# Expert blocks as two halves of 32 tokens, expert weights loaded in pairs, expert 1 always second

## The chip, the core and the metric

The kernel runs on one core of one Trainium2 chip. The metric is device time in microseconds (us) of one execution, from the first to the last instruction and what lies around them. The core has TensorE (matrix products, PE in the rows; its loads of the stationary operand are PEld), VectorE (DVE), ScalarE (ACT), GpSimd (POOL), SyncE (SP, which only issues transfers here) and 16 DMA engines, which all queues share.

## The reference, cut to what matters

One step of a model with one layer: 512 latent and 128 context tokens of 1024 channels go through two token mixers and a gated residual, and then through a mixture of 16 experts, to which the change belongs. All values are 32-bit floats.

```
h      = rmsnorm(x) * (1 + scale2) + shift2            # 640 x 1024
scores = sigmoid(h @ router_w)                         # 640 x 16
each token: the best of 4 groups, in it the best 2 experts, weights normed to 1
y[t]   = sum over its 2 experts e of  wts * (silu(h[t] @ w_gate[e]) * (h[t] @ w_up[e])) @ w_down[e]
out    = rmsnorm(x + gate2 * y)
```

w_gate, w_up and w_down of an expert are 1024 x 1024 each, 12.58 MB in all. The 1280 pairs of token and expert fall on the experts as the reference routes the inputs: 61, 56, 33, 58, 85, 65, 108, 88, 204, 49, 134, 209, 39, 26, 36, 29 for experts 0 to 15. In blocks of 64 tokens that makes 28 blocks: four for experts 8 and 11, three for 10, two for 4, 5, 6 and 7, one for each of the others.

## The kernel before, in words

Up to about 720 us the mixers run, then routing, then the expert phase up to about 1407 us, then the final sums and norms. The change is in the last three.

**Routing.** VectorE turns the scores (`logit_in`) into ranks, places and row numbers (L1525 to L1618). `dest_ready` says which row of the buffer `x_sorted` each token goes to, and GpSimd then scatters the 640 rows twice by ten indirect transfers (L678). `route_ready` comes later, with the integers that the loops read: the expert of each block, the first block of each expert, the order of the experts. That order is a fixed rule: expert 0 first, then by token counts the largest, the smallest, the second largest, the second smallest, and so on. So before it is 0, 11, 13, 8, 15, 10, 2, 6, 14, 7, 12, 4, 9, 5, 1, 3. Expert 0 needs no scatter: TensorE picks its tokens from `h2` by a 0/1 matrix (`pick0`, L2255) as soon as their places are known.

**A block.** The 64 tokens lie as 64 stationary columns (`x_blk_t`), so two products share TensorE's columns side by side (partitions 0 to 63 and 64 to 127 of the output). `gates(s)` multiplies them with piece s of gate and up weights, s = 0 to 7: the first four pieces finish the first 512 hidden columns, the last four the others. ScalarE takes silu, VectorE the product (L1669), TensorE transposes it by the identity (`turn_act`, L2242), ScalarE copies it to `act_t`. `down(f)`, f = 0 to 7, multiplies with w_down, and in between TensorE transposes the next block's tokens (`turn_x`, L2226), which ScalarE copies (L955). Every weight piece is used once in a block. VectorE copies the result to `y_blk` (L1690). ScalarE's queue loads the tokens of the block after next (`load_x`) and stores `y_blk` to `y_sorted`, each as two transfers of 64 rows x 512 columns, spread over 64 partitions.

**Weights.** SyncE issues all weight transfers in order, in pieces of 512 KB (`w_slot`: 24 pieces are one expert). For each expert: first the ten staged pieces (gate and up of s = 0 to 4) into the buffers `stage`, as soon as each is free (L536); then `load_rest`: the other six gate and up pieces as the last block of the expert before frees their slots (`gu_done`, L546 and L548), and the eight w_down pieces as that block's downs free theirs (`down_done`, L557). GpSimd copies the staged pieces into the slots (L692) once the last block of the expert before has used them. The last expert is not staged: all its pieces go straight into the slots. For the second expert SyncE waits for `route_ready`, issues five staged pieces, waits for the scatter, loads its tokens, and issues the other five (L559 to L572).

**The end.** The last two blocks do not go through `y_sorted`. After the last down, TensorE transposes ten 0/1 weight matrices (`pick`, L2315), ScalarE copies them, and TensorE adds the two blocks' rows to the tokens (L2325).

## Time and profile before

| | |
|---|---|
| median of 3 runs | 1444.61 us (1433.77 to 1446.91) |
| profiled execution | 1438.59 us, of it the span 1436.8 us |
| busy in the span | PE 1337.9 us (93%), DVE 414.1 us (29%), ACT 263.3 us (18%), POOL 235.1 us (16%) |
| mean granted TensorE clock | 0.969 |
| DMA | 322.30 MB, mean 224 GB/s |
| chain that ended last | PE 72%, DMA 13%, DVE 5% of the span |

The shares are averages over a mixer part and an expert part with different limits, so the expert part is read from windows between the starts of its blocks. A multiplication of 32-bit floats stands in the trace as two MATMUL records and two LDWEIGHTS records. Records of products that run side by side overlap, so a group's busy time is less than its count times its mean.

### The profile page before, as it was taken

How to read it: one execution, taken by the hardware profiler on the slowest of the kernel's cores; microseconds unless marked ns; L12 is line 12 of the kernel's file. 1: busy time of each engine (PE TensorE's matmuls, PEld its weight loads, DVE VectorE, ACT ScalarE, POOL GpSimd, SP SyncE). 2: the span in 40 equal slices, each digit the busy share in tenths (PEclk: the TensorE clock that was granted, in tenths of full speed). 3: DMA queues.
4: the chain of work that ended last, by engine and by line, in shares of the span. 5: the costliest groups of instructions: out<-in, count | busy, mean ns of one | idle time of the engine just before them, and what ended most of it. 6: DMA issues, size and time to landing. Idle time of an engine off the chain costs nothing.

```text
span 1436.8 us, 25808 instructions
## 1 busy us (share of the span) xinstructions
PE 1337.9 (93%) x10155; PEld 837.8 (58%) x10156; DVE 414.1 (29%) x886; ACT 263.3 (18%) x401; POOL 235.1 (16%) x285
## 2 busy tenths in 40 slices
PE   5899999977999999999958999999999999999975
PEld 3688778756676677764434455555555555454532
DVE  4692870375622210113362000000000000000065
ACT  3305002243125000001111111111111111111102
POOL 0033403200000000000023022012022222223310
PEclk9899999998999999999979999999999999999997
DMA  7459632345430412514088619819949999999993
GB/s 303 150 130 391 149 71 68 80 148 194 148 131 3 177 44 78 215 39 167 15 336 343 257 44 383 340 29 350 393 151 398 379 403 381 404 379 397 383 401 122
DMA packets 92365, 322.30 MB, mean 224 GB/s; under 512 B 12000, under 2 KB 12384, under 8 KB 91536
## 3 DMA queue, kind: packets, MB, share of 16 engines
q1 hardware_dynamic: 72304, 268.77, 49.5%
q0 software_dynamic: 11216, 38.41, 8.7%
q10 hardware_dynamic: 8784, 14.24, 3.2%
q8 instruction: 46, 0.75, 0.2%
q14 instruction: 15, 0.12, 0.0%
HBM read 286.18 MB, written 33.10 MB: 222 GB/s over the span
## 4 chain that ended last, share of the span: by engine, by line
PE 72%; DMA 13%; DVE 5%; issue 3%; SPq 3%; ACT 2%; POOL 0%; POOLq 0%; DVEq 0%; ACTq 0%
PE ps L2236 18%; PE ps L1771 11%; PE ps L2247 10%; PE ps L1759 9%; DMA expert_w<-in_w_down 9%; PE ps L2150 5%; PE ps L2199 5%; SPq L557 3%; PE ps L1863 2%; PE ps L1946 2%; DMA expert_w<-in_w_up 2%; PE ps L2242 1%; DMA x_sorted<-h,router_ints 1%; PE ps L1832 1%; PE ps L2226 1%
## 5 line engine op out<-in xcount | busy, mean ns | idle before, releaser
L2236 PE MATMUL ps<-expert_w,x_block_t 128*64 128x256 f32 x3584 | 403.8, 382 | 15.1 <-issue 6.5
L2236 PEld LDWEIGHTS ps<-expert_w,x_block_t 128*64 128x64 f32 x3584 | 256.0, 137 | 163.1 <-issue 31.5
L2247 PE MATMUL ps<-expert_w,act_t 128*64 128x512 f32 x896 | 213.9, 604 | 3.6 <-DMA expert_w<-in_w_down 2.6
L1771 PE MATMUL ps<-h_t,weight_ring 128*128 128x320 f32 x640 | 178.4, 435 | 0.0
L1771 PEld LDWEIGHTS ps<-h_t,weight_ring 128*128 128x128 f32 x640 | 121.5, 191 | 50.9 <-issue 2.8
L1759 PE MATMUL ps<-h_t,weight_ring 128*128 128x320 f32 x512 | 145.4, 447 | 2.8 <-ACT h_t L749 2.8
L1669 DVE TENSOR_TENSOR activations<-silu_tmp,ps 128x256 f32<-128x256 f32 x56 | 23.6, 421 | 375.9 <-ACT silu_tmp L967 375.9
L1759 PEld LDWEIGHTS ps<-h_t,weight_ring 128*128 128x128 f32 x512 | 100.1, 197 | 45.2 <-issue 6.9
L2247 PEld LDWEIGHTS ps<-expert_w,act_t 128*64 128x64 f32 x896 | 57.8, 136 | 103.1 <-issue 78.2
L692 POOL COPY expert_w<-staged 128x1024 f32<-128x1024 f32 x42 | 43.9, 1044 | 414.5 <-PE ps L2236 269.0
L1690 DVE COPY y_block<-ps 128x512 f32<-128x512 f32 x25 | 17.3, 692 | 188.7 <-PE ps L2247 188.7
L2199 PE MATMUL ps<-w_out_sb,merged 128*128 128x512 f32 x160 | 70.3, 595 | 0.0
L967 ACT ACTIVATE silu_tmp<-ps 128x256 f32<-128x256 f32 x56 | 21.6, 385 | 244.6 <-PE ps L2236 236.4
L692 POOL COPY expert_w<-gathered 128x1024 f32<-128x1024 f32 x56 | 57.9, 1043 | 14.9 <-DMA gathered<-in_w_gate 11.5
L967 ACT ACT_TABLE_LOAD x27 | 34.6, 1283 | 132.2 <-issue 132.2
L2199 PEld LDWEIGHTS ps<-w_out_sb,merged 128*128 128x128 f32 x160 | 29.8, 190 | 35.3 <-issue 35.3
L723 ACT ACTIVATE gates<-ps 128x640 f32<-128x640 f32 x16 | 11.3, 704 | 162.8 <-PE ps L1771 162.8
L970 ACT ACTIVATE act_t<-ps 128x256 f32<-128x256 f32 x56 | 21.5, 384 | 100.6 <-PE ps L2242 100.6
L2150 PE MATMUL ps<-y_s,weight_ring 128*128 128x320 f32 x128 | 37.5, 448 | 0.0
L1863 PEld LDWEIGHTS ps<-weight_ring,h_t 128*128 128x128 f32 x320 | 35.9, 192 | 0.2
L1863 PE MATMUL ps<-weight_ring,h_t 128*128 128x128 f32 x320 | 35.9, 275 | 0.0
L2150 PE MATMUL ps<-y_hg,weight_ring 128*128 128x320 f32 x128 | 35.8, 432 | 0.0
(362 smaller groups left out, 1224.2 us busy)
## 6 DMA issues: line engine op xcount, KB each, us to landing
expert_w<-in_w_down SPq DMA_DIRECT2D x128, 512.0 KB, 13.2
weight_ring<-in_stream SPq DMA_DIRECT2D x98, 512.0 KB, 4.9
expert_w<-in_w_gate SPq DMA_DIRECT2D x58, 512.0 KB, 11.8
expert_w<-in_w_up SPq DMA_DIRECT2D x58, 512.0 KB, 12.8
staged<-in_w_gate SPq DMA_DIRECT2D x28, 512.0 KB, 14.0
gathered<-in_w_gate SPq DMA_DIRECT2D x28, 512.0 KB, 16.0
gathered<-in_w_up SPq DMA_DIRECT2D x28, 512.0 KB, 16.5
x_sorted<-zero POOLq DMA_DIRECT2D x18, 512.0 KB, 13.8
```

Source lines behind the costliest of these rows:

```text
L557: sp.dma_start(w_slot[3 * f + 2][:, :, :], w_down[bass.ds(e, 1), f, :, :, :] .rearrange("a p k c -> p (a k) c")).then_inc(dn_in[f], 16)
L692: nc.gpsimd.tensor_copy(w_slot[3 * f + s % 2][:, :, :].rearrange("p k c -> p (k c)"), stage[s])\
L967: nc.scalar.activation(silu[:, a, :], ps[:, 2 * a, 0:256], ACT.Silu).then_inc(silu_ready, 1)
L1669: vec.tensor_tensor(acts[:, a, :], silu[:, a, :], ps[:, 2 * a + 1, 0:256], ALU.mult).then_inc(prod_ready, 1)
L1759: last = mm(pair(job)[:, a, :], w[:, k, :], h_t[:, k, a * HALF:(a + 1) * HALF], start=(k == 0), stop=(k == KD - 1))
L1771: last = mm(pair(job)[:, a, :], w[:, k, :], h_t[:, k, a * HALF:(a + 1) * HALF], start=(k == 0), stop=(k == KD - 1))
L1863: last = mm(pair_flat(job)[:, 0, m * P:(m + 1) * P], h_t[:, k, c * P:(c + 1) * P], ring[:, slots[m], k, :], start=(k == 0), stop=(k == KD ...
L1946: last = mm(pair(job)[:, g2, i * NB + lo:i * NB + hi], lhs, rhs, start=False, stop=(i == 3 and ri == 1 and lo > 0), skip_group_check=True)
L2150: last = mm(bank(job)[:, 0:HALF], br[:, 4 * w + k, :], y[:, k, a * HALF:(a + 1) * HALF], start=(k == 0), stop=(k == 3))
L2199: last = mm(bank(job), merged[:, k, c * P:(c + 1) * P], wo[:, k, 512 * half:512 * half + 512], start=(k == 0), stop=(k == KD - 1))
L2236: last = mm(ps[MB * g:MB * g + MB, 2 * half + w, 0:256], x_blk_t[:, 2 * kp + k2, :], rows[:, at_col:at_col + 256], start=(kp == 0 and k2 = ...
L2247: last = mm(ps[MB * half:MB * half + MB, 4, :], act_t[:, 4 * (f // 4) + 2 * (f % 2) + f // 2 % 2, :], w_slot[3 * f + 2][:, 4 * half:4 * ha ...
```

## The change

A block of 64 tokens is worked as two halves of 32. The 32 tokens are 32 stationary columns, and four products share TensorE's columns (four quarters of the output columns on partitions 0, 32, 64 and 96). `gates(h, k)` multiplies half h with rows k of gate and up at once, 512 columns wide, into one PSUM bank for each half; all eight k run for half 0, then all eight for half 1, and only half 1 counts `gu_done` up. `down(h, j)` does the same with w_down; only half 1 counts `down_done`. Tokens, silu, product and result lie as four groups of 32 partitions (one for each quarter of 256 columns), so the transposes are made by VectorE in squares of 32 x 32, without TensorE and ScalarE. Gate and up rows, and pairs of w_down rows, are now laid side by side in memory, and the pieces that go straight into the slots are transfers of 1 MB; staged pieces stay at 512 KB.

The token loads and result stores are again two transfers for each block, one for each half: 32 rows of memory, read or written as 4 quarters x 32 rows x 256 columns, against 128 partitions.

Expert 1 is always second (its key is set to 2^20), so five of its ten staged pieces are asked for behind `logit_in`, before `route_ready`; the other five still follow the scatter. The order becomes 0, 1, 13, 11, 15, 8, 2, 10, 14, 6, 12, 7, 9, 4, 3, 5. The last two blocks leave the loop; their downs take both halves together (`down_both`), and the transposes of `pick` move between gates and downs of the last but one.

Left out of the diff below: the removed lines (they stand above), the loop of the first block on VectorE, ScalarE's lines for the last two blocks, names of semaphores, the placement tables.

```diff
+SUB = MB // 2
+Q = 4
+QC = D // Q
...
+        w_gu_sb = [at(f"expert_gu{k}", end + 4096 - (u + 1) * 8192, [P, 2, D]) for k, u in enumerate(GU_PLACE)]
+        w_dn_sb = [at(f"expert_dn{m}", end + 4096 - (u + 1) * 8192, [P, 2, D]) for m, u in enumerate(DN_PLACE)]
+        x_blk = at("x_block", qs0, [P, 2, QC])
+        x_blk_t = at("x_block_t", qs0 + 2048, [P, 2, KD, SUB])
+        act_t = at("act_t", qs0 + 4096, [P, KF, 2, SUB])
...
+            first_gates(range(0, 2))
+            first_gates(range(2, 3))
...
+            first_gates(range(3, 7))
...
+            first_gates(range(7, 8))
+            first_downs(range(0, 2))
...
+            first_downs(range(2, 4))
...
+                sp.dma_start(stage[s], w_gu[bass.ds(e, 1), s // 2, :, s % 2, :]
+                             .rearrange("a p c -> p (a c)")).then_inc(stage_in[s], 16)
...
+                    sp.dma_start(w_gu_sb[f][:, :, :].rearrange("p w c -> p (w c)"), w_gu[bass.ds(e, 1), f, :, :, :]
+                                 .rearrange("a p w c -> p (a w c)")).then_inc(gu_in[f], 16)
...
+                for m in range(DN):
+                    sp.wait_ge(down_done, b * KF + (2 * m + 2))
+                    sp.dma_start(w_dn_sb[m][:, :, :].rearrange("p j c -> p (j c)"), w_dn[bass.ds(e, 1), m, :, :, :]
+                                 .rearrange("a p j c -> p (a j c)")).then_inc(dn_in[m], 16)
 
             sp.wait_ge(act_took, h2_job("L", CH - 1) + 1)
+            sp.wait_ge(logit_in, 1)
+            def second_staged(pieces):
+                for s in pieces:
+                    sp.dma_start(stage[s], w_gu[1, s // 2, :, s % 2, :]).then_inc(stage_in[s], 16)
+            second_staged(range(STAGED - 5))
...
             sp.wait_ge(route_ready, 1)
...
             sp.wait_ge(x_scattered, 16 * 2 * CH)
...
+            for h in range(2):
+                sp.dma_start(x_blk[:, h, :], x_sorted[MB + SUB * h:MB + SUB * h + SUB, :].rearrange("t (q c) -> q t c", q=Q))\
+                    .then_inc(x_blk_in, 16)
+            sp.wait_ge(picked0, 1)
+            second_staged(range(STAGED - 5, STAGED))
+            load_rest(first_b, 1, STAGED)
...
+            def take_gates(h):
+                nc.scalar.activation(silu[:, h, :], ps[:, h, QC:2 * QC], ACT.Silu).then_inc(silu_ready, 1)
...
+                for h in range(2):
+                    act.dma_start(x_blk[:, h, :], x_sorted[bass.ds(row + SUB * h, SUB), :].rearrange("t (q c) -> q t c", q=Q))\
                         .then_inc(x_blk_in, 16)
...
+                    act.wait_ge(half_done, i + 1)
+                    take_gates(0)
+                    act.wait_ge(gu_done, i * KF + KF)
+                    take_gates(1)
+                    act.wait_ge(xt_copied, i + 2)
                     load_x(i * MB + 2 * MB)
                     act.wait_ge(y_copied, i + 2)
...
+                    for h in range(2):
+                        act.dma_start(y_sorted[bass.ds(i * MB + SUB * h, SUB), :].rearrange("t (q c) -> q t c", q=Q),
+                                      y_blk[:, h, :]).then_inc(y_stored, 16)
...
-            done(vec.memset(key[:, 0:1], -1.0))
+            note(vec.memset(key[:, 0:1], -1.0))
+            done(vec.memset(key[:, 1:2], float(1 << 20)))
...
+            dve.wait_ge(picked0, 1)
+            vec.transpose(x_blk_t[:, :, :, :].rearrange("p h k t -> p (h k t)"), ps[:, 5, :]).then_inc(xt_copied, 1)
...
-            note(vec.tensor_copy(rint[:, TOTAL:TOTAL + 1], ob[:, 0:1]))
...
+            def take_prod(h):
+                vec.tensor_tensor(acts[:, h, :], silu[:, h, :], ps[:, h, 0:QC], ALU.mult).then_inc(prod_ready, 1)
+            def turn_act(h):
+                vec.transpose(act_t[:, :, h, :], acts[:, h, :].rearrange("p (j l) -> p j l", l=SUB)).then_inc(act_ready, 1)
+            def turn_x():
+                vec.transpose(x_blk_t[:, :, :, :].rearrange("p h k t -> p (h k t)"),
+                              x_blk[:, :, :].rearrange("p h c -> p (h c)")).then_inc(xt_copied, 1)
...
             with dve.Fori(1, NBLK) as i:
...
+                    for h in range(2):
+                        dve.wait_ge(silu_ready, i * 2 + (h + 1))
+                        take_prod(h)
+                        dve.wait_ge(prod_ready, i * 2 + (h + 1))
+                        turn_act(h)
+                    dve.wait_ge(x_blk_in, i * 32 + 32)
+                    turn_x()
                     dve.wait_ge(down_done, i * KF + KF)
                     dve.wait_ge(y_stored, i * 32 + 32)
...
+                    vec.tensor_copy(y_blk[:, :, :].rearrange("p h c -> p (h c)"), ps[:, 4, :]).then_inc(y_copied, 1)
...
+            def gates(h, k):
+                for g in range(Q):
+                    last = mm(ps[SUB * g:SUB * g + SUB, h, :].rearrange("p (w c) -> p w c", w=2), x_blk_t[:, h, k, :],
+                              w_gu_sb[k][:, :, QC * g:QC * g + QC], start=(k == 0), stop=(k == KD - 1))
+                if h == 1:
+                    last.then_inc(gu_done, 1)
+                elif k == KD - 1:
+                    last.then_inc(half_done, 1)
+            def down(h, j):
+                for g in range(Q):
+                    last = mm(ps[SUB * g:SUB * g + SUB, 4, QC * h:QC * h + QC], act_t[:, j, h, :],
+                              w_dn_sb[j // 2][:, j % 2, QC * g:QC * g + QC],
+                              start=(j == 0), stop=(j == KF - 1))
+                if h == 1:
+                    last.then_inc(down_done, 1)
...
+            def down_both(j):
                 for half in range(2):
...
+                    last = mm(ps[MB * half:MB * half + MB, 4, :], act_t[:, j, :, :].rearrange("p h t -> p (h t)"),
+                              w_dn_sb[j // 2][:, j % 2, 512 * half:512 * half + 512],
+                              start=(j == 0), stop=(j == KF - 1))
...
+            for h in range(2):
+                for c in range(CH):
+                    for q4 in range(Q):
+                        last = mm(ps[SUB * q4:SUB * q4 + SUB, 5, QC * h:QC * h + QC], pick0[:, c, SUB * h:SUB * h + SUB],
+                                  h2[:, c, QC * q4:QC * q4 + QC], start=(c == 0), stop=(c == CH - 1))
...
+            def wait_gates(e, k):
+                if k < STAGED // 2:
+                    pe.wait_ge(slot_filled, e * STAGED + (2 * k + 2))
+                else:
+                    pe.wait_ge(gu_in[k], e * 16 + 16)
             with pe.Fori(1, NBLK) as i:
...
+                with pe.If(i < last2):
                     e = pe.value_load(rint[0:1, bass.ds(i, 1)], min_val=0, max_val=EXPERTS - 1)
                     pe.wait_ge(xt_copied, i + 1)
...
+                    for k in range(KD):
+                        wait_gates(e, k)
+                        gates(0, k)
+                    for k in range(KD):
+                        gates(1, k)
+                    pe.wait_ge(act_ready, i * 2 + 1)
+                    pe.wait_ge(y_copied, i + 1)
+                    for j in range(KF):
+                        if j % 2 == 0:
+                            pe.wait_ge(dn_in[j // 2], e * 16 + 16)
+                        down(0, j)
+                    pe.wait_ge(act_ready, i * 2 + 2)
+                    for j in range(KF):
+                        down(1, j)
...
+            for u in range(2):
+                e = pe.value_load(rint[0:1, bass.ds(last2 + u, 1)], min_val=0, max_val=EXPERTS - 1)
+                pe.wait_ge(xt_copied, last2 + (u + 1))
+                for k in range(KD):
+                    wait_gates(e, k)
+                    gates(0, k)
+                for k in range(KD):
+                    gates(1, k)
+                if u == 0:
+                    pe.wait_ge(pick_ready, 1)
+                    for n in range(2 * CH):
+                        last = nc.tensor.transpose(ps[:, (7, 5, 6)[n // 4], (n % 4) * P:(n % 4 + 1) * P],
+                                                   pick[:, n // CH, n % CH, :, :].rearrange("p a t -> p (a t)"), ident)
+                    last.then_inc(pick_turned, 1)
+                pe.wait_ge(act_ready, last2 * 2 + (2 * u + 2))
+                pe.wait_ge(y_copied, last2 + (u + 1))
+                for j in range(KF):
+                    if j % 2 == 0:
+                        pe.wait_ge(dn_in[j // 2], e * 16 + 16)
+                    down_both(j)
...
+        "w_gu": np.stack([expert_rows(a["moe_w_up"][0]), expert_rows(a["moe_w_gate"][0])], axis=3),
+        "w_dn": expert_rows(a["moe_w_down"][0]).reshape(EXPERTS, DN, 2, P, D).transpose(0, 1, 3, 2, 4),
```

## Rows read from the trace of the kernel before

**Rows 1.** The page, 40 equal slices of the span: TensorE's busy tenths, DMA's.

```profile
PE   5899999977999999999958999999999999999975
...
DMA  7459632345430412514088619819949999999993
```

**Rows 2.** Stretches between block starts: length, busy by engine, TensorE clock, DMA share, GB/s.

```profile
824.89:847.35 22.46, 22.46 (x170) 12.05 (x168) 1.54 (x3) 3.42 (x6) 0.00 (x0) 1.00 0.10 23
847.35:961.32 113.97, 112.97 (x842) 60.09 (x840) 7.68 (x15) 17.09 (x30) 20.33 (x20) 1.00 0.65 244
961.32:1052.21 90.89, 90.28 (x675) 48.18 (x672) 6.14 (x12) 13.68 (x24) 20.32 (x20) 1.00 0.79 300
1120.63:1189.11 68.48, 67.85 (x504) 36.07 (x505) 4.58 (x10) 10.26 (x18) 20.68 (x20) 1.00 1.02 390
```

**Rows 3.** The same view, two short stretches of the expert phase.

```profile
1175.00:1177.00 2.00, 2.00 (x22) 1.35 (x20) 0.00 (x0) 0.20 (x1) 0.00 (x0) 1.00 1.04 416
1167.00:1169.00 2.00, 2.00 (x22) 1.34 (x20) 0.00 (x0) 0.56 (x1) 1.69 (x2) 1.00 1.05 327
```

**Rows 4.** Timeline of TensorE in one block: start, length, line, operation.

```profile
824.89 8.80 PE L2236 MATMUL ps<-expert_w,x_block_t 128*64 128x256 f32 x80
833.63 0.44 PE L2242 MATMUL ps<-constants,activations 128*128 128x128 f32 x2
834.00 5.40 PE L2236 MATMUL ps<-expert_w,x_block_t 128*64 128x256 f32 x48
...
844.14 0.66 PE L2226 MATMUL ps<-constants,x_block 128*128 128x128 f32 x4
```

**Rows 5.** Timeline of TensorE, products with 32 stationary columns, four side by side.

```profile
38.44 1.08 PE L1786 MATMUL ps<-weight_ring,c_silu 128*32 128x128 f32 x32
...
718.52 0.65 PE L2174 MATMUL ps<-h_t,router_w_scaled 128*32 128x128 f32 x16
```

**Rows 6.** The page, costliest groups: the half-block steps of VectorE and ScalarE.

```profile
L1669 DVE TENSOR_TENSOR activations<-silu_tmp,ps 128x256 f32<-128x256 f32 x56 | 23.6, 421 | 375.9 <-ACT silu_tmp L967 375.9
...
L1690 DVE COPY y_block<-ps 128x512 f32<-128x512 f32 x25 | 17.3, 692 | 188.7 <-PE ps L2247 188.7
...
L967 ACT ACTIVATE silu_tmp<-ps 128x256 f32<-128x256 f32 x56 | 21.6, 385 | 244.6 <-PE ps L2236 236.4
```

**Rows 7.** Timeline of SyncE's queue around two experts: start, length, line, transfers.

```profile
1131.97 0.33 SPq L546 DMA_DIRECT2D expert_w<-in_w_gate  x1
...
1154.44 0.33 SPq L546 DMA_DIRECT2D expert_w<-in_w_gate  x1
...
1161.69 12.06 SPq L557 DMA_DIRECT2D expert_w<-in_w_down  x8
```

**Rows 8.** The page, DMA queues: packets, MB, share of 16 engines' span.

```profile
q1 hardware_dynamic: 72304, 268.77, 49.5%
...
q10 hardware_dynamic: 8784, 14.24, 3.2%
```

**Rows 9.** DMA issues by line: count, KB each, median us to landing where known.

```profile
x_block<-x_sorted ACTq DMA_DIRECT2D x56, 128.0 KB
y_sorted<-y_block ACTq DMA_DIRECT2D x52, 128.0 KB, 6.2
```

**Rows 10.** Chain of waits at the start of the expert phase: start, length, what.

```profile
755.16 12.88 DMA x_sorted<-h,router_ints
```

**Rows 11.** Timeline there: first gates, and the first staged piece of the second expert.

```profile
744.38 7.55 PE L2236 MATMUL ps<-expert_w,x_block_t 128*64 128x256 f32 x67 [0.69 <-ACT x_block_t L955]
...
750.72 0.01 SPq L536 DMA_DIRECT2D staged<-in_w_gate  x1
```

**Rows 12.** Chain of waits at the end, from the last down to the last sums.

```profile
1406.88 4.48 issue
...
1415.26 4.97 PE ps L2325 x12
```

More of the change, by code:

```diff
@@ L248, in hybrid_step @@
                  y_last_rows[:, 0:D], y_last_rows[:, D:2 * D], at("staged5", qs0 + 36864, [P, D])[:, :]] + got
-        assert end + 8192 <= top[0] and len(stage) == STAGED and qs0 + 40960 <= end - 23 * 4096
+        assert end + 9216 <= top[0] and len(stage) == STAGED and qs0 + 40960 <= end - 23 * 4096
         fin = [at(f"final{i}", pool0 + (10 + i) * 4096, [P, D]) for i in range(CH)]
@@ L290, in hybrid_step @@
         gu_in = [sem(f"gu_in{s}") for s in range(KF)]
-        dn_in = [sem(f"dn_in{s}") for s in range(KF)]
+        dn_in = [sem(f"dn_in{s}") for s in range(DN)]
         stage_in = [sem(f"stage_in{s}") for s in range(STAGED)]
@@ L1701, in _ @@
                 add_some(ahead)
-                dve.wait_ge(silu_ready, last2 * 2 + (2 * u + 1))
-                take_prod(0)
-                add_some(beside)
-                dve.wait_ge(silu_ready, last2 * 2 + (2 * u + 2))
-                take_prod(1)
+                for h in range(2):
+                    dve.wait_ge(silu_ready, last2 * 2 + (2 * u + h + 1))
+                    take_prod(h)
+                    dve.wait_ge(prod_ready, last2 * 2 + (2 * u + h + 1))
+                    turn_act(h)
+                    if h == 0:
+                        add_some(beside)
+                if u == 0:
+                    dve.wait_ge(x_blk_in, last2 * 32 + 32)
+                    turn_x()
                 add_some(behind)
@@ L2223, in _ @@
             pe.wait_ge(pick0_ready, 1)
-            def turn_x():
-                for j in range(4):
-                    last = nc.tensor.transpose(ps[:, 6, j * P:(j + 1) * P], x_blk[:, j * P:(j + 1) * P], ident)
-                last.then_inc(xt_done, 1)
-            def gates(s):
-                half, kp = s // 4, s % 4
-                for k2 in range(2):
-                    for w in range(2):
-                        rows = w_slot[3 * s + w][:, :, :].rearrange("p k c -> p (k c)")
-                        for g in range(2):
-                            at_col = 512 * k2 + 256 * g
-                            last = mm(ps[MB * g:MB * g + MB, 2 * half + w, 0:256], x_blk_t[:, 2 * kp + k2, :],
-                                      rows[:, at_col:at_col + 256], start=(kp == 0 and k2 == 0), stop=(kp == 3 and k2 == 1))
-                last.then_inc(gu_done, 1)
@@ L2240, in turn_act @@
-            def turn_act(a):
-                for j in range(2):
-                    last = nc.tensor.transpose(ps[:, 5 + 2 * a, j * P:(j + 1) * P], acts[:, a, j * P:(j + 1) * P], ident)
-                last.then_inc(act_turned, 1)
-            def down(f):
+            def gates(h, k):
[6 more added lines that the diff above has]
+                    last.then_inc(half_done, 1)
@@ L2250, in down @@
                 last.then_inc(down_done, 1)
             pe.wait_ge(act_took, h2_job("L", CH - 1) + 1)
-            for c in range(CH):
-                for g in range(2):
-                    last = mm(ps[MB * g:MB * g + MB, 5, :], pick0[:, c, :], h2[:, c, 512 * g:512 * g + 512],
-                              start=(c == 0), stop=(c == CH - 1))
+            for h in range(2):
+                for c in range(CH):
+                    for q4 in range(Q):
+                        last = mm(ps[SUB * q4:SUB * q4 + SUB, 5, QC * h:QC * h + QC], pick0[:, c, SUB * h:SUB * h + SUB],
+                                  h2[:, c, QC * q4:QC * q4 + QC], start=(c == 0), stop=(c == CH - 1))
@@ L2280, in _ @@
-            pe.wait_ge(route_ready, 1)
-            blocks = pe.value_load(rint[0:1, TOTAL:TOTAL + 1], min_val=EXPERTS, max_val=NBLK)
+            for k in range(KD):
+                pe.wait_ge(gu_in[k], 16)
+                gates(0, k)
+            for k in range(KD):
+                gates(1, k)
+            for h in range(2):
+                pe.wait_ge(act_ready, h + 1)
+                for j in range(KF):
+                    if h == 0 and j % 2 == 0:
+                        pe.wait_ge(dn_in[j // 2], 16)
+                    down(h, j)
@@ L2309, in _ @@
-                pe.nop()
-            pe.wait_ge(pick_ready, 1)
-            pe.wait_ge(xt_copied, blocks + 1)
-            pe.nop()
-            for n in range(2 * CH):
-                last = nc.tensor.transpose(ps[:, (7, 5, 6)[n // 4], (n % 4) * P:(n % 4 + 1) * P],
-                                           pick[:, n // CH, n % CH, :, :].rearrange("p a t -> p (a t)"), ident)
-            last.then_inc(pick_turned, 1)
+                    for k in range(KD):
+                        wait_gates(e, k)
+                        gates(0, k)
```

193 lines of the change are left out of this document (46 added, 147 removed).

## The prediction

> **What bounds the kernel now.** I began with the 40 slices: from slice 22 on TensorE is busy nearly throughout, and the DMA engines, idle at times in slices 21 to 30, are full from slice 31 on [rows 1]. So "TensorE bound" is only half of it. Cutting the expert phase at block starts shows both limits. A block whose weights are resident takes 22.46 us with DMA at 0.10; its engines have room. But a cycle of one single-block expert and one two-block expert (three blocks, 3 x 22.46 = 67.4 us of TensorE) takes 68.48 us with DMA share at 1.02 [rows 2]: there DMA has nothing left either. Cycles with a three- or four-block expert stand at 0.79 and 0.65. A faster block therefore pays in the middle blocks of large experts; elsewhere what counts is when weights come and which engine carries what.
>
> Write T for the start of the last block of a large expert. In the 68.48 us cycle T is 1120.63. The next expert's rest (7.34 MB: six gate and up pieces, eight downs) is asked for from T + 11.3, the rest of the one behind it from T + 33.8, and SyncE is still issuing its downs at T + 53 [rows 7]. A full DMA moves 416 GB/s where no rows are stored [rows 3], so an expert (12.58 MB) is 30.2 us, its ten staged pieces 12.6, its rest 17.6. Rest, staged, rest make 47.8 us; two blocks' rows (below) add 3.4: T + 62.5. The block ends at T + 68.5, of which 0.9 is the last down piece, so 5.1 us lie in landing and in dips, such as the 327 GB/s beside a store [rows 3]. I keep those 5.1.
>
> **TensorE, gain.** A block now has 80 + 48 gate records, two transposes of activations and one of tokens [rows 4]. The columns streamed do not change: 64 products of 256 columns two at a time become 64 of 512 four at a time. Does four at a time run at full rate? 32 records of 128 columns take 1.08 us, 16 take 0.65 [rows 5]: 16 more cost 0.43, 27 ns each. At 2 cycles a column and 2.4 GHz a lone record would take 107, so four do run at once; two at a time, 80 records of 256 columns in 8.80 us fit the same 2 cycles [rows 4]. So gates are 13.65 us (128 x 256 columns x 2 cycles / 2.4 GHz / 2), downs half as much, 6.83; with 0.1 for joints a block is 20.6, 1.9 less. The first picks (`pick0`) stream as many columns as before. The Trainium skill ("TensorE: Matmul & The Clock Gate", "Part 3: Packing small matmuls") gives only 3.07 times for four row tiles and 2.38 for three column tiles; by that a block would be near 26.2 us, an estimate from that page, and the end at least 1437 + 28 x 3.7 = 1541 us. The rows speak against it.
>
> **Edits that I cost at nothing.** Silu 0.39, product 0.42 [rows 6], VectorE's transpose (not in the trace; 0.3 to 1.4 us, I take the 0.69 of a 512-column copy, as the nearest in size [rows 6]): 1.5 us, hidden for half 0 by 6.83 us of gates and for half 1 by 3.41 us of downs; uncovered, up to 3 us a block. The transpose of picked tokens puts 0.7 us ahead of `route_ready`, and one memset 0.06, but SyncE's next wait, the scatter, ends later anyway [rows 10]. First gates start about 1 us earlier than 744.38 [rows 11] (two copies and a TensorE transpose fall away); expert 1's weights decide there. GpSimd's ten copies now begin at T + 7.7 and end by T + 18.2, within the block. Two waits are new. SyncE's for `logit_in` has passed by the time its queue gets there (first expert's loads stand ahead). VectorE's for the next tokens now stands ahead of the result copy: behind it queue that copy and its store, and TensorE's next gates and ScalarE's next load wait for the transpose, so a late token load stalls the block; its price is in the row term.
>
> **Weights, loss.** Slots come free only in half 1, and half 0 already needs every piece. The rest is asked for at T + 12.5 (gate 5 of half 1: 6.83 + 6 x 0.85, and 0.6 to issue, as before), and after the last down pair lands there are still 0.9 + 3.4 = 4.3 us of downs instead of 0.9. So a cycle cannot begin to use TensorE's gain: 12.5 + 47.8 + rows + 5.1 + 4.3 = T + 69.7 + rows.
>
> **Rows, the term that decides.** A block has two loads and two stores. Queue 10 has 108 such transfers [rows 9] of 64 packets, one of 128 earlier, and 16 closing packets each: 108 x 64 + 128 + 109 x 16 = 8784, exactly the row [rows 8]. So each was cut over all 16 engines; its outermost count is 64. The queue took 3.2% of 16 x 1436.8 us for 14.24 MB, 51.7 us a MB, so 106 ns for 2 KB [rows 8]: 16 packets on each engine, 1.7 us a block. Afterwards the outermost index counts four quarters, and the packets are 1 KB: 512 a block. Lower end: cut over 16 engines again, 32 packets at 53 ns, 1.7 us. Upper end: one quarter on each of four engines, 128 packets on each, 6.8 us at 53 ns by bytes, 13.6 if a packet keeps its 106. I take 6.8: what is cut along an index that counts four goes to four engines, and 53 ns because queue 1's longer packets cost nearly as much by bytes, 42.3 us a MB [rows 8]. Every weight transfer spans all engines, so the four loaded ones set when it lands. The Trainium skill ("DMA: Bandwidth & Descriptors", section "Why a DMA increments its semaphore by 16 and not by 1") says the same of the cut: the largest count up to 16 that divides both sides' outermost sizes, here 4. No row here shows such a case.
>
> **The sum (span).** The scatter ended at 768.04 [rows 10] beside five staged pieces issued from 750.72 [rows 11]; these 2.6 MB (6.3 us) now go earlier, so I set 764. Then block 1's rows 3.4, five staged pieces 6.3, expert 1's rest 17.6, next rows 3.4: 794.7. Each further single expert adds 30.2 + 6.8: expert 13 at 831.7, expert 11 at 868.7; its first block ends 9.4 later, 878.1, and T is two blocks on, 919.3. Cycles with four row transfers (13.6) take 83.3, plus 20.6 for each middle block: experts 15 and 8 (two middle ones) 124.5, experts 2 and 10 103.9 (90.89 before [rows 2]), three two-block cycles 249.9 (68.48 each before): T = 1397.6. Experts 3 and 5 close it: 7.34 + 12.58 MB from T + 12.5, again 47.8 + 13.6 + 5.1, 1.7 for the last pair by `down_both`: T + 80.7; the last block 13.65 + 6.83 + 2 uncovered: 1500.8. The tail was 1406.88 to 1436.8; 8.4 us of it go, up to the first sum at 1415.26 [rows 12], and 1.5 for VectorE's products come out of its cover: 23.0. Span **1524 us**, timed 1526 as the profiled run is 1.8 above its span. That run is 6 us under the median, so on the median's scale **1530**.
>
> **Rivals.** (A) *Rows stay spread over 16 engines*: 3.4 in place of 13.6 a cycle. T = 904.1, cycles 73.1, 93.7 and 114.3, end 1447, about 1455 on the median's scale, from 1420 (if the 5.1 us shrink with longer packets) to 1465. For it: all transfers of before close on 16 engines [rows 8]. Against it: none of them counts under 64 outermost. It is the way to "not slower", and decides at the row price: each us a block is worth 15 us (77 / 5.1), so within 1% of before needs at most about 2 us a block. (B) *TensorE alone bounds*: 28 blocks x 1.9 and the tail's 7 give 1377; against it stands the share of 1.02 [rows 2]. (C) *Four at a time does not hold*: if the 0.22 us that 16 records take beyond their rate [rows 5] comes with every 16 of 256 records, a block is 24.0, 28 x 1.5 us over before even where weights are ready, near 1490 to 1550. The Trainium skill's figures for packed tiles, named above, would be this one.
>
> **Numbers.** Forecast 57%, with its own range 1485 to 1565 (43 to 106 ns a packet, more of it hidden in cycles with long experts); A 30%, of it 9 faster, 13 within 1%, 8 slower; B 9%; C 4%. A run's spread of 0.9% sets what counts as a change. Faster by over 1% 18%, within 13%, slower 69%. The range 1425 to 1560 leaves out B, some of A and the dearest packets, about 2 in 10.
>
> **What would show it.** Queue 10 with 104 x 128 packets and 4 closing ones each (13,872 with the early transfer), not 15,120; blocks of 20.6 where weights are resident; no transposes on TensorE; cycles of some 83 us in which TensorE waits for tokens or weights; first-half gates that wait. If block starts in two-block cycles lie 61 to 70 us apart, the row term was wrong.

## The result, and the profile after

| | before | after |
|---|---|---|
| median | 1443.09 us (1433.77 to 1446.91, 4 runs) | 1529.84 us (1524.89 to 1531.46, 4 runs) |
| profiled execution, span | 1438.59, 1436.8 us | 1528.25, 1526.3 us |
| mean granted TensorE clock | 0.969 | 0.925 |

The ratio is 1.0605, with a 95% interval from 1.0547 to 1.0664: the change makes the kernel 6% slower. The forecast was 1530 us.

The page of the profile after, TensorE's and DMA's busy tenths, and the two queues that carry weights and rows:

```profile
PE   5899999978999999998767799799799797979784
...
DMA  7369622345404125122999914942966979797943
...
q1 hardware_dynamic: 54840, 268.76, 47.1%
...
q10 hardware_dynamic: 13872, 13.72, 2.7%
```

TensorE now has gaps throughout the expert phase, where it was full before [rows 1]. Queue 10 has 13,872 packets, as the prediction's list said: 104 transfers of 128 packets with 4 closing ones each, and 144 of the early transfer. It moved its bytes at 48 us of engine time a MB, about as before [rows 8]: what changed is on how many engines.

That it is four can be read where rows move alone. A result store stands by itself from 1149.4 us on; the view of DMA for that stretch:

```profile
q10 hardware_dynamic: 227, 0.23, 25.6%
```

25.6% of 16 engines is 4.1 engines. That the share alone could also be 16 engines a quarter busy is answered by the four closing packets of each transfer, and by the same store cut over 16 engines (first experiment), which stands at 54.9%. Stretches between block starts of after (length, busy by engine, TensorE clock, DMA share, GB/s): a block with resident weights, the cycles with a four-block, a three-block and a two-block expert:

```profile
882.58:903.51 20.93, 20.85 (x257) 8.57 (x257) 2.97 (x7) 2.05 (x3) 0.00 (x0) 1.00 0.18 66
924.43:1046.84 122.41, 111.42 (x1280) 41.88 (x1281) 15.32 (x31) 10.25 (x15) 20.29 (x20) 0.93 0.61 227
1046.84:1147.18 100.34, 89.93 (x1024) 33.25 (x1025) 12.36 (x25) 8.20 (x12) 20.29 (x20) 0.91 0.72 272
1147.18:1227.08 79.90, 69.73 (x768) 24.79 (x769) 9.24 (x18) 6.15 (x9) 20.29 (x20) 0.89 0.84 320
```

The block fell from 22.46 to 20.93 us, the cycles rose by 8.4, 9.5 and 11.4 us [rows 2]. The two-block cycle again, DMA by 40 slices of 2 us:

```profile
DMA  0210003899999999999999999999999999999994
GB/s 0 69 63 0 0 0 49 357 414 435 410 366 365 362 381 367 377 379 349 387 411 412 421 414 430 396 380 386 380 367 364 388 371 394 375 373 396 410 412 185
```

Before, DMA is full in such a cycle [rows 2]. Now no weights move for its first 13 us: SyncE, which asks for them, waits there for the products of half 1, 39.1 us in one piece that ends at T + 12.5 (T is the start of the last block of a large expert, here 1147.18). SyncE's wait, with its count and its longest:

```profile
SPq L549 <- PE ps L2239: 39.1, 1, 39.1
```

TensorE in the block that decides the cycle, the first of expert 6:

```profile
1189.10 1.06 PE L2239 MATMUL ps<-expert_gu,x_block_t 128*32 128x512 f32 x8
1191.15 1.07 PE L2239 MATMUL ps<-expert_gu,x_block_t 128*32 128x512 f32 x8 [0.98 <-POOL expert_gu L701]
1194.35 1.93 PE L2239 MATMUL ps<-expert_gu,x_block_t 128*32 128x512 f32 x8 [2.13 <-POOL expert_gu L701]
...
1206.37 1.07 PE L2239 MATMUL ps<-expert_gu,x_block_t 128*32 128x512 f32 x8 [1.54 <-DMA expert_gu<-in_w_gu]
1209.61 10.47 PE L2239 MATMUL ps<-expert_gu,x_block_t 128*32 128x512 f32 x72 [2.17 <-DMA expert_gu<-in_w_gu]
1219.90 7.08 PE L2248 MATMUL ps<-expert_dn,act_t 128*32 128x256 f32 x128
```

Half 0 waits piece by piece, until the last gate piece lands at T + 62.4; then 17.5 us of products follow without a wait. The downs, which the prediction took for the last to land, hardly wait in the whole run, as TensorE's two groups on the page show (count, then busy, mean ns, then idle time before and what ended most of it):

```profile
L2239 PE MATMUL ps<-expert_gu,x_block_t 128*32 128x512 f32 x3584 | 450.6, 653 | 98.9 <-POOL expert_gu L701 53.5
...
L2248 PE MATMUL ps<-expert_dn,act_t 128*32 128x256 f32 x3328 | 185.0, 379 | 0.8 <-DMA expert_dn<-in_w_dn 0.7
```

The groups of VectorE, in the same columns:

```profile
L1665 DVE STREAM_TRANSPOSE act_t<-activations 128x256 f32<-128x256 f32 x56 | 24.9, 445 | 1.9
L1668 DVE STREAM_TRANSPOSE x_block_t<-x_block 128x512 f32<-128x512 f32 x27 | 18.6, 688 | 39.6 <-DMA x_block<-x_sorted 39.6
L1698 DVE COPY y_block<-ps 128x512 f32<-128x512 f32 x25 | 17.3, 691 | 207.8 <-DMA y_sorted<-y_block 147.8 <-PE ps L2248 60.0
```

Before, the copy of a result waited for TensorE alone [rows 6]; now mostly for the store of the block before.

### The profile page after: what moved, and what is told of

Same layout as the page of the kernel before. It is cut to its first block, busy times and chain, and to the rows that moved or that the text cites. A ratio compares the mean times of both kernels' runs of the same rounds, so it can differ in the third digit from the quotient of the medians.

```text
span 1526.3 us, 30149 instructions
## 1 busy us (share of the span) xinstructions
PE 1340.1 (88%) x12483; PEld 728.2 (48%) x12484; DVE 457.1 (30%) x970; ACT 223.3 (15%) x315; POOL 236.3 (15%) x285
## 3 DMA queue, kind: packets, MB, share of 16 engines
q10 hardware_dynamic: 13872, 13.72, 2.7%
## 4 chain that ended last, share of the span: by engine, by line
PE 62%; DMA 17%; SPq 9%; DVE 6%; issue 3%; ACT 2%; POOL 0%; ACTq 0%; DVEq 0%; POOLq 0%
PE ps L2239 15%; PE ps L1784 10%; PE ps L1772 9%; PE ps L2248 8%; DMA expert_dn<-in_w_dn 6%; SPq L544 5%; DMA expert_gu<-in_w_gu 5%; PE ps L2163 5%; PE ps L2212 5%; DMA y_sorted<-y_block 3%; PE ps L1876 2%; SPq L554 2%; SPq L562 2%; PE ps L1959 2%; PE ps L1984 1%
## 5 line engine op out<-in xcount | busy, mean ns | idle before, releaser
L2239 PE MATMUL ps<-expert_gu,x_block_t 128*32 128x512 f32 x3584 | 450.6, 653 | 98.9 <-POOL expert_gu L701 53.5
L2239 PEld LDWEIGHTS ps<-expert_gu,x_block_t 128*32 128x32 f32 x3584 | 114.5, 116 | 423.4 <-issue 259.8
L2248 PE MATMUL ps<-expert_dn,act_t 128*32 128x256 f32 x3328 | 185.0, 379 | 0.8 <-DMA expert_dn<-in_w_dn 0.7
L2248 PEld LDWEIGHTS ps<-expert_dn,act_t 128*32 128x32 f32 x3328 | 108.9, 110 | 83.2 <-issue 15.5
L701 POOL COPY expert_gu<-staged 128x1024 f32<-128x1024 f32 x42 | 43.7, 1040 | 474.5 <-PE ps L2239 308.2
L1698 DVE COPY y_block<-ps 128x512 f32<-128x512 f32 x25 | 17.3, 691 | 207.8 <-DMA y_sorted<-y_block 147.8
L701 POOL COPY expert_gu<-gathered 128x1024 f32<-128x1024 f32 x56 | 57.2, 1040 | 22.4 <-DMA gathered<-in_w_gu 22.3
L732 ACT ACTIVATE gates<-ps 128x640 f32<-128x640 f32 x16 | 11.2, 703 | 162.8 <-PE ps L1784 162.8
L2256 PE MATMUL ps<-expert_dn,act_t 128*64 128x512 f32 x64 | 18.2, 735 | 16.8 <-DVE act_t L1665 16.8
## 6 DMA issues: line engine op xcount, KB each, us to landing
expert_dn<-in_w_dn SPq DMA_DIRECT2D x64, 1024.0 KB, 19.6
expert_gu<-in_w_gu SPq DMA_DIRECT2D x58, 1024.0 KB, 14.4
```

What stands on the lines that cost most here:

```text
L701: nc.gpsimd.tensor_copy(w_gu_sb[f][:, s % 2, :], stage[s])\
L2239: last = mm(ps[SUB * g:SUB * g + SUB, h, :].rearrange("p (w c) -> p w c", w=2), x_blk_t[:, h, k, :], w_gu_sb[k][:, :, QC * g:QC * g + QC], ...
L2248: last = mm(ps[SUB * g:SUB * g + SUB, 4, QC * h:QC * h + QC], act_t[:, j, h, :], w_dn_sb[j // 2][:, j % 2, QC * g:QC * g + QC], start=(j = ...
```

## Experiments

Two theories stood against each other. R is the prediction's row term: token loads and result stores lie on four DMA engines and hold up the weights there. L is the late release: half 0 needs every piece, slots come free only in half 1, and the rows do not matter. Ratios are to the kernel before, run beside each on the same chip.

**Rows on 16 engines.**

```diff
-for h in range(2):
-    act.dma_start(x_blk[:, h, :], x_sorted[bass.ds(row + SUB * h, SUB), :].rearrange("t (q c) -> q t c", q=Q))
+for qr in range(Q):
+    act.dma_start(x_blk[SUB * qr:SUB * qr + SUB, :, :], x_sorted[bass.ds(row, MB), QC * qr:QC * qr + QC]
+                  .rearrange("(h t) c -> t h c", h=2))
 # the stores in the same way; waits count 64 a block in place of 32
```

> The changed kernel, with its token loads and result stores cut otherwise and nothing else: four transfers a block in place of two, each with the 32 tokens as its outermost index and 64 packets of 1 KB. The bytes and the packets' size stay. Theory R (the row term: rows on four DMA engines set when weights land): packets on all 16 engines, 1.7 us a block instead of 6.8, so a cycle of three blocks falls from 80 us to 70 to 73, and 15 such steps of 5.1 us give 1450 us, from 1430 to 1470. Rival L (the late release: slots come free only in half 1 and half 0 needs every piece, whatever the rows do): cycles stay at 78 to 81, the time at 1515 to 1535.

Measured: 1454.53 us, ratio 1.0126 (1.0083 to 1.0169). Its queue 10, and one of its cycles of three blocks (the same view as above):

```profile
q10 hardware_dynamic: 16784, 13.73, 3.1%
```

```profile
1181.85:1253.40 71.55, 65.74 (x768) 24.95 (x769) 9.08 (x19) 6.16 (x9) 20.33 (x20) 0.95 0.96 373
```

Bytes and packet size are those of after; 208 transfers of 64 packets and 16 closing ones make the count. The cycles fell from 80 to 71.6 us, and some 69 us of the loss are gone (0.0479 of 1440). R holds. The prediction's rival A had described just this kernel: span 1447 (measured 1449.0), T of expert 11 at 904.1 (902.17), cycles of 73.1 (71.6). A store that stands by itself for 2 us, from 1111.9 us on, is now on more than four engines (54.9% of 16):

```profile
q10 hardware_dynamic: 320, 0.26, 54.9%
```

How the four engines hold up weights shows in what queue 1 has moved when the last gate piece lands. From the rest's issue up to that piece there are 15.7 MB of weights (six gate pieces, ten staged pieces, eight downs, six gate pieces). Queue 1 in that stretch, in after (T + 12.5 to T + 62.4) and in this kernel (T + 12.5 to T + 56.6):

```profile
q1 hardware_dynamic: 3212, 18.22, 95.7%
```

```profile
q1 hardware_dynamic: 2923, 16.08, 92.3%
```

The mean DMA share, the last but one number, is 1.00 in both stretches:

```profile
1159.66:1209.61 49.95, 39.88 (x457) 14.44 (x449) 5.29 (x10) 3.71 (x5) 15.94 (x16) 0.88 1.00 378
```

```profile
1194.33:1238.44 44.11, 38.42 (x457) 14.60 (x449) 5.17 (x10) 3.72 (x5) 15.97 (x16) 0.92 1.00 388
```

So in after the engines are not idle: 2.5 MB of later pieces have already come when the piece that TensorE waits for is complete, and 0.4 MB here. The difference, 2.1 MB at 378 GB/s, is 5.7 us, all of the time between the two stretches (5.8 us). That it is the engines without rows that run ahead is the reading that fits; no view shows single engines. Over the whole span after is 77.3 us longer than this kernel: TensorE waits 34.9 us more before its gates (98.9 and 64.0) and 11.2 more before the last downs (16.8 and 5.6), and its products take 30.9 us more (1340.1 and 1309.2 busy).

**The kernel before, loads on two engines.**

```diff
-for g in range(2):
-    act.dma_start(x_blk[MB * g:MB * g + MB, :], x_sorted[bass.ds(row, MB), 512 * g:512 * g + 512])
+act.dma_start(x_blk[:, :], x_sorted[bass.ds(row, MB), :].rearrange("t (g c) -> g t c", g=2))
```

> The kernel before, with its two token loads a block made one transfer whose outermost index counts two; the stores stay as they were. Theory R: a load's 128 packets of 2 KB lie on two engines, 64 x 106 ns = 6.8 us there, so a block's rows cost 7.7 us on them instead of 1.7; a cycle of 68.5 us becomes 80, and with some 6.5 cycles in which DMA has no slack the time is 1515 us, from 1490 to 1530. Rival L: nothing about the slots has changed, so only a later token load counts, under 1 us a block: 1440 to 1460.

Measured: 1531.57 us, ratio 1.0632 (1.0582 to 1.0681). Its queue 10, and a cycle that took 68.48 us before [rows 2]:

```profile
q10 hardware_dynamic: 7944, 14.24, 2.9%
```

```profile
1087.82:1167.03 79.21, 70.66 (x506) 35.66 (x503) 4.99 (x10) 10.24 (x18) 20.29 (x20) 0.98 0.88 325
```

28 loads of 128 packets and 2 closing ones, the 52 stores of 80 as before and the early transfer's 144 make the count. One access pattern of 256 KB a block, in a kernel that is otherwise the one before, costs as much as the whole change. R again, 1532 us for the 1515 expected and 2 us above its range. Late tokens are not the reason: TensorE waits for them 12 us in all, nearly all of it at once at the start of the expert phase, while its waits before the gates rise from 15.1 us to 63.7, most of them for weights. Its gates before, and in this kernel:

```profile
L2236 PE MATMUL ps<-expert_w,x_block_t 128*64 128x256 f32 x3584 | 403.8, 382 | 15.1 <-issue 6.5
```

```profile
L2234 PE MATMUL ps<-expert_w,x_block_t 128*64 128x256 f32 x3584 | 423.5, 393 | 63.7 <-POOL expert_w L691 34.8
```

**Weight pieces taken by both halves in turn.**

```diff
-for k in range(KD):
-    wait_gates(e, k)
-    gates(0, k)
-for k in range(KD):
-    gates(1, k)
+# (h, k): (0,0) (1,0) (0,1) (1,1) ... (0,5) (1,5), then (0,6) (0,7) (1,6) (1,7)
+for h, k in gate_order():
+    if h == 0:
+        wait_gates(e, k)
+    gates(h, k)
 # downs: 0 to 3 of each half, then both halves of each further one; half 0 sums in bank 3
```

> The changed kernel, with both halves of each weight piece taken one after the other instead of half by half: gates and up of both halves for pieces 0 to 5, then pieces 6 and 7 of half 0 and of half 1; downs 0 to 3 of each half, then both halves of each further one (half 0's sums in a bank of their own). The rows stay on four engines. Theory R: engines 0 to 3 need 60.4 + 13.6 = 74 us a cycle, so cycles of 75 to 80 us and 1490 to 1525 us. Rival L: the rest is asked for about 2 us earlier (gate 5 ends at T + 10.3), and the last gate to land is followed by 9.7 us of products and not by 17.5; cycles of about 70 us, 1430 to 1455 us.

Measured: 1531.26 us, ratio 1.0637 (1.0594 to 1.0681): no gain, 6 us above R's range. Three cycles of it:

```profile
1141.96:1216.93 74.97, 65.91 (x768) 24.46 (x769) 9.24 (x18) 6.15 (x9) 20.28 (x20) 0.98 0.87 328
1216.93:1306.50 89.57, 66.88 (x768) 25.53 (x769) 9.07 (x18) 5.82 (x9) 20.62 (x20) 0.90 0.83 317
1306.50:1381.30 74.80, 65.68 (x769) 24.58 (x769) 9.29 (x18) 6.15 (x9) 20.29 (x20) 0.98 0.89 336
```

Two are the 75 us of R's bound. In the middle one something else waits, VectorE and TensorE in order of time:

```profile
1241.14 13.94 PE L2239 MATMUL ps<-expert_gu,x_block_t 128*32 128x512 f32 x128 [1.85 <-DVE x_block_t L1668]
...
1257.70 0.69 DVE L1698 COPY y_block<-ps 128x512 f32<-128x512 f32 x1 [16.69 <-DMA y_sorted<-y_block]
...
1262.34 0.42 DVE L1662 TENSOR_TENSOR activations<-silu_tmp,ps 128x256 f32<-128x256 f32 x1 [3.95 <-ACT silu_tmp L968]
...
1263.30 8.97 PE L2248 MATMUL ps<-expert_dn,act_t 128*32 128x256 f32 x128 [8.22 <-DVE act_t L1665]
```

VectorE waits in order: the copy of the last result waits for a late store, behind it stands the product of the next block, and TensorE's downs wait for that. The page of this run has 47.3 us of such waits; in after the downs wait 0.8 us for everything:

```profile
L2248 PE MATMUL ps<-expert_dn,act_t 128*32 128x256 f32 x3328 | 200.2, 397 | 64.6 <-DVE act_t L1665 47.3
```

So on four engines rows have a second price, their own lateness, as soon as the weights come earlier. Whether another order of VectorE's steps would avoid it was not tried.

**Both edits.**

> Both edits at once: rows on 16 engines, weight pieces taken by both halves in turn. If R and L both bind, cycles are 66 to 70 us (DMA 60.4 + 3.4 + about 5, TensorE 62.8) and the time 1395 to 1430 us, less than either alone. If R alone binds it is as with the rows alone, 1440 to 1460; if L alone, as with the pieces alone.

Measured: 1431.63 us, ratio 0.9957 (0.9934 to 0.9979): 0.4% faster than before, and 2 us above the range for both binding.

```profile
1170.88:1238.35 67.47, 63.37 (x768) 24.78 (x769) 9.04 (x19) 6.15 (x9) 20.58 (x20) 1.00 1.02 396
```

So L is real too, worth 24 us (0.0169 of 1440), but only once the rows are spread: then DMA is full again at 67.5 us a cycle. TensorE at the last gate piece of this cycle:

```profile
1225.90 2.78 PE L2239 MATMUL ps<-expert_gu,x_block_t 128*32 128x512 f32 x24 [1.49 <-DMA expert_gu<-in_w_gu]
```

That is T + 55.0 where it was T + 56.6, and 12.5 us of products and waits stand behind it instead of 15.0: of the 4.1 us that a cycle loses, 1.6 come ahead of this piece, as the rest is asked for at T + 10.8 and not at T + 12.5, and 2.5 behind it.

**Loads or stores alone on 16 engines.**

> The changed kernel with only its token loads cut over 16 engines, the result stores left on four. If the row term is a sum over the transfers on the four engines, a block's rows cost them 3.4 + 0.85 = 4.25 us instead of 6.8, a cycle 75 us, the time 1530 - 15 x 2.55 = 1492 us, from 1475 to 1505. If what counts is VectorE's wait for late stores (147.8 us of its idle time), little changes: 1515 to 1535. If it is the wait for late tokens, nearly all goes: 1450 to 1470.

> The changed kernel with only its result stores cut over 16 engines, the token loads left on four: the other half. By the sum over the four engines the same 4.25 us a block as with the loads alone, which gave 1497 us: 1485 to 1505. Rival: VectorE's waits for a store (147.8 us idle) are themselves what costs, so that this half brings more than the other, 1460 to 1475; or the late tokens are, and it brings little, 1515 to 1530.

Measured: loads alone 1497.10 us, ratio 1.0400 (1.0360 to 1.0440); stores alone 1516.20, ratio 1.0528 (1.0487 to 1.0569). Of the 69 us that both bring, the loads bring 30 and the stores 11; a sum over the four engines gave 38 for each. The first lies in its range; the second does not, but in that of the rival by which late tokens cost, and the loads alone deny that rival. VectorE's copy in the two kernels, loads alone and then stores alone:

```profile
L1698 DVE COPY y_block<-ps 128x512 f32<-128x512 f32 x25 | 17.3, 692 | 135.7 <-PE ps L2248 96.8 <-DMA y_sorted<-y_block 38.9
```

```profile
L1698 DVE COPY y_block<-ps 128x512 f32<-128x512 f32 x25 | 17.3, 692 | 116.4 <-PE ps L2248 97.1 <-DMA y_sorted<-y_block 19.3
```

With the loads gone from the four engines the store wait falls from 147.8 to 38.9 us and the time by 30; with the stores gone it falls further, to 19.3, and the time only by 11: VectorE's wait is no measure of the cost. What goes with the time is TensorE's wait before its gates, 98.9 us in after, with the stores alone on 16 engines 95.9, with the loads alone 75.5, with both 64.0. Stores alone, loads alone, both:

```profile
L2239 PE MATMUL ps<-expert_gu,x_block_t 128*32 128x512 f32 x3584 | 445.6, 648 | 95.9 <-POOL expert_gu L701 53.5
```

```profile
L2239 PE MATMUL ps<-expert_gu,x_block_t 128*32 128x512 f32 x3584 | 445.5, 650 | 75.5 <-POOL expert_gu L701 42.9
```

```profile
L2239 PE MATMUL ps<-expert_gu,x_block_t 128*32 128x512 f32 x3584 | 427.1, 628 | 64.0 <-POOL expert_gu L701 34.3
```

That the two halves do not add up could come from late stores moving themselves into the 13 us in which no weights move; that was not tried and stays open. That loads and stores lie on the same four engines is assumed in the sum; no view names the engines. The Trainium skill ("DMA: Bandwidth & Descriptors", section "Why a DMA increments its semaphore by 16 and not by 1") says that such a transfer takes the lowest-numbered engines, which no run here shows.

**The order of experts.** In the kernel before, only the key of expert 1 is raised:

```diff
-done(vec.memset(key[:, 0:1], -1.0))
+note(vec.memset(key[:, 0:1], -1.0))
+done(vec.memset(key[:, 1:2], float(1 << 20)))
```

> The kernel before with one line of the change alone: expert 1's sort key raised, so that it is taken second (its staged pieces are still asked for after the routing). Theory O: the order is worth nothing in sum. Two single-block experts move from the end to the start; the start of the last block of expert 11 moves from 847.35 to 905 us (three experts' weights at 30.2 us and rows at 1.7 us a block instead of one expert, then the blocks of 22.46 us), and from the last block of expert 4 on 121 us are left instead of 179: 1435 to 1445 us. Rival: the weights at the start, with no long expert to hide them, cost the 30 us of one expert, 1465 to 1470.

Measured: 1452.69 us, ratio 1.0097 (1.0066 to 1.0127): 14 us slower, between the two ranges and in neither. Undone in the kernel with both edits, and in the one with its rows on 16 engines:

> Both edits (rows on 16 engines, pieces taken by both halves in turn), with the order of experts of before: the largest expert second, its staged pieces asked for after the routing. By theory O the sum stays, 1425 to 1440 us; what it may lose is the 6 us for which the early pieces were asked sooner.

> The changed kernel with its rows on 16 engines and the order of experts of before (largest second, its pieces asked for after the routing); the halves stay as they are. If the order costs the 14 us that it cost in the kernel before, 1440 us; if the 6 us that it cost beside the pieces taken in turn, 1448. Then it is about as fast as the kernel before, and the late release uses up what TensorE gained.

Measured: 1425.31 us, ratio 0.9904 (0.9870 to 0.9938), 8 us less than with the new order, at the lower end of its range; and 1463.34 us, ratio 1.0177 (1.0151 to 1.0203), 7 us more where 14 or 6 less were expected. In both pairs the intervals of the two versions touch, so 8 less and 7 more are hardly clear of noise; the 14 us in the kernel before are. Order and early pieces were not tried one without the other in the changed kernel. Whether the sign turns, and why, stays open.

**The end.** Both edits and two more:

```diff
-with pe.Fori(1, NBLK) as i:
-    with pe.If(i < last2):
+with pe.Fori(0, (NBLK + 3) // 5) as o:
+    with pe.If(o * 5 + 1 < last2):
+        with pe.Fori(0, 5) as step:
+            i = o * 5 + step + 1
+            with pe.If(i < last2):
...
-                    if h == 0:
-                        add_some(beside)
+                add_some(beside)
```

> Both edits (rows on 16 engines, pieces taken by both halves in turn) and two at the end: TensorE's loop in nested steps of five, so that it runs through 2 empty steps and not 9 after block 25, and VectorE's six sums of the last block put behind its second half's product and transpose. Expected: the 6.4 us idle before block 26 falls to about 2, the 8.1 us idle before the last downs to about 1; but VectorE has its 20 sums of 1.24 us to do after the gathers either way, so that of some 11 us only 2 to 6 come out: 1425 to 1430 us. If VectorE isn't the bound there, 1420.

Measured: 1431.99 us, ratio 0.9959 (0.9938 to 0.9981): nothing gained, where 2 to 6 us were expected. TensorE at the end of this kernel:

```profile
1351.10 11.56 PE L2238 MATMUL ps<-expert_gu,x_block_t 128*32 128x512 f32 x104 [1.49 <-issue]
...
1394.01 7.09 PE L2255 MATMUL ps<-expert_dn,act_t 128*64 128x512 f32 x32 [1.44 <-DVE act_t L1665]
...
1411.96 3.79 PE L2345 MATMUL ps<-y_last,last_tokens_t 64*128 64x512 f32 x8 [8.95 <-DVE y_last L1657]
```

Both waits shrank as expected, from 6.42 and 8.11 us; seven empty loop steps less are 4.9 us, 0.7 each. What they gave came back as one wait of 8.95 us: VectorE's sums set the end. The same with the old order:

> Rows on 16 engines, pieces taken by both halves in turn, the order of before, and the two edits at the end (nested loop, VectorE's six sums behind). There the last downs waited 15.2 us for VectorE, not 8.1, but its sums bound the end as they did with the new order: 1420 to 1426 us, at best 5 us under the version without the edits at the end.

Measured: 1422.01 us, ratio 0.9886 (0.9864 to 0.9908). This is the fastest version, 1.1% under the kernel before; the 3 us to the version without the edits at the end are within the noise.

## Why the prediction was right, and where it was not

The span was 1526.3 for 1524, made of three parts, of which none is as close: the forecast has the first 5.1 us too short, the second 14.3 too long, the third 11.4 too short.

| part of the span (us) | forecast | measured |
|---|---|---|
| up to T of expert 11 | 919.3 | 924.4 |
| from there to T of expert 4 | 478.3 | 464.0 |
| from there to the end | 126.4 | 137.8 |

**Rows.** The cut (four engines), the packet's price (53 ns; the row of queue 10 gives 49) and the slope hold: 69 us for 5.1 us a block in after is 13.5 us for each, and 91 us for 6 us in the kernel before is 15.2; forecast was 15. What fails is the sum within a cycle. The 15.7 MB from the rest's issue to the last gate piece are 37.8 us at 416 GB/s; they took 50.0 us in after (T + 12.5 to T + 62.4) and about 44 with rows on 16 engines (up to T + 56.6). So the four engines cost 6 us there and not the 10.2 counted; some of the rows move in the 13 us that have no weights. That the slope came out even so is in part luck. By the sums of the forecast and of rival A, rows on four engines cost 15 us up to T of expert 11, 51 in the five cycles and 11 after them; between the two kernels they cost 22, 41 and 14.

**Weights.** The rest is asked for at T + 12.5, as forecast. The failed step is "after the last down pair lands there are still 0.9 + 3.4 = 4.3 us of downs": the last landing that counts is a gate piece, and behind it stand half 1's gates and all downs, 17.5 us. Behind that gate piece the sum has 10.1 us for the last eight downs to land (4.2 MB at 416 GB/s) and those 4.3, together 14.4: 3.1 too few. Ahead of it, with all rows, landing and dips put there, the sum has 37.8 + 13.6 + 5.1 = 56.5 us, where 50.0 were measured: 6.5 too many. Together a cycle takes 79.9 to 81.3 us for 83.3.

**A term that was missing.** After its waits TensorE's granted clock is lower (0.89 in the cycle, 1.00 in resident blocks). The 72 records behind the last gate piece take 10.47, 9.65 and 9.84 us in the three two-block cycles (clock 0.75 to 0.81 in that stretch), and 7.93 in those with rows on 16 engines (clock 1.00). That is 1.7 to 2.5 us of the 8 to 9.5 between the cycles of the two kernels. Over the span TensorE is busy 30.9 us longer for the same 12,483 instructions, at a mean clock of 0.925 for 0.953.

**TensorE.** A block is 20.93 us for 20.6: four products of 32 columns do run at once at full rate. The Trainium skill's figures for packed tiles ("TensorE: Matmul & The Clock Gate", "Part 3: Packing small matmuls"), by which the prediction estimated a block near 26.2, do not fit this trace. Rival C falls, and so does B: DMA is full at 67.5 us a cycle even in the better version.

**At nothing.** Silu, product and VectorE's transpose (0.45 us) are hidden in resident blocks as forecast. First gates start at 742.21, forecast some 743. The order of experts has no price of its own in the prediction, only its place in the sum; in the kernel before it cost 14 us.

**The end.** "8.4 us of it go" missed where they went. TensorE at the end of after:

```profile
1436.68 6.14 PE L2239 MATMUL ps<-expert_gu,x_block_t 128*32 128x512 f32 x40 [6.41 <-issue]
...
1462.63 9.41 PE L2256 MATMUL ps<-expert_dn,act_t 128*64 128x512 f32 x32 [4.78 <-DVE act_t L1665]
...
1497.97 8.82 PE L2256 MATMUL ps<-expert_dn,act_t 128*64 128x512 f32 x32 [12.05 <-DVE act_t L1665]
```

The empty loop steps that followed the last down before [rows 12] now stand ahead of block 26. And half 1's product stands on VectorE behind six steps of its sums, which need gathered rows, which need the last store: 12.05 us of waiting, 5.39 with rows on 16 engines, but 13.73 with the loads alone there and 14.46 with the stores alone, so that neither of the two sets it by itself. The last block takes 34.7 us for 22.5, what follows it 19.6 for 23.0. The error of 11 us at the end and that of the cycles, 14 us the other way, hide each other in the total. The total was right for its main reason, rows on four engines, and by luck closer than its parts.

## What to carry to other kernels

Before a layout changes, look at the outermost count of every transfer that it touches: 256 KB of loads and 256 KB of stores a block on 4 engines instead of 16 cost 5%, and 256 KB of loads on 2 engines 6%. The DMA share does not show it: it was 1.00 in the stretch that decides, with the rows on 4 engines and on 16. A transfer that stays small in bytes can still hold up those that use all engines. And a faster engine pays only if its buffers are released and needed in the same order: here spreading the rows and taking the pieces in turn were each short of it, together they beat the kernel before, by 0.4%.

## What the runs showed of the hardware

A row transfer beside weights takes far longer than alone: by the counts of packets the two queues take turns. With rows on 16 engines, in 4 us from 1157 us on:

```profile
q1 hardware_dynamic: 256, 1.49, 89.0%
q10 hardware_dynamic: 256, 0.21, 15.6%
```

and in after, in 20 us from 1189 us on:

```profile
q1 hardware_dynamic: 1336, 7.57, 97.7%
q10 hardware_dynamic: 336, 0.33, 4.9%
```

The first is one for one. The second is 84 row packets on each of four engines beside 84 weight packets on each of 16; in other stretches of 8 to 20 us it is 0.6 to 1.1 for one. So a row packet comes every 0.24 us on an engine, and the 64 that one engine has of a store would take about 15 us, an estimate from that count; measured, two stores landed 12 us behind the load ahead of them (1187.36 to 1199.28 and 1221.76 to 1233.65, by VectorE's waits). Alone, 227 of a store's 264 packets went in 3 us. On 16 engines each has 16 of them. The Trainium skill ("DMA: Bandwidth & Descriptors", section "Queues, rings and completion order") says that an engine takes the queues in turn and drains a whole packet of typically 9 to 17 descriptors before it goes on; the counts here are about one for one; in what order they go, and whether a record is such a packet, no view shows.

The rule for the cut is the one that the prediction cites from the Trainium skill ("DMA: Bandwidth & Descriptors", section "Why a DMA increments its semaphore by 16 and not by 1"): outermost counts of 4, 2 and 32 gave 4, 2 and 16 closing packets.
